# Dense gate table written by accumulating indirect DMA from GpSimd in place of ones-and-zeros matmuls

**Profiler page.** One profiled execution on the slowest core, in us unless ns is written; L12 is line 12 of the kernel. 1 busy time (PEld: TensorE's weight loads), 2 busy tenths in 40 slices (PEclk: granted clock), 3 DMA queues, 4 the chain that ended last, 5 costly groups with the idle time before them and its releaser, 6 DMA issues.

```text
span 2212.4 us, 32288 instructions
## 1 busy us (share of the span) xinstructions
PE 2127.7 (96%) x13760; PEld 1866.6 (84%) x13760; DVE 1475.1 (67%) x1847; ACT 828.9 (37%) x757; POOL 443.7 (20%) x348
## 2 busy tenths in 40 slices
PE   5799999999999999999999999999999999999996
PEld 0377788878999999999999999978888888888885
DVE  3336785553588787989895333446787777777667
ACT  0131452242333334454554333334344444343333
POOL 0000000000000000000000000075677776766000
PEclk8899999999999999999999999999999999999998
DMA  9987667767345555565666556587889888998751
GB/s 398 389 334 303 267 268 308 314 232 283 147 165 192 179 193 193 174 230 213 212 213 230 177 191 226 179 288 241 291 286 316 296 293 281 312 307 286 228 171 65
DMA packets 168000, 545.94 MB, mean 247 GB/s; under 512 B 29744, under 2 KB 79280, under 8 KB 129200
## 3 DMA queue, kind: packets, MB, share of 16 engines
q1 hardware_dynamic: 82288, 432.71, 54.8%
q10 hardware_dynamic: 72112, 75.83, 10.1%
q0 software_dynamic: 13456, 35.32, 4.4%
HBM read 503.66 MB, written 39.89 MB: 246 GB/s over the span
## 4 chain that ended last, share of the span: by engine, by line
PE 89%; DMA 6%; DVE 2%; ACT 1%; issue 1%; ACTq 0%; SPq 0%; DVEq 0%
PE ps L1571 16%; PE ps L1572 15%; PE ps L1577 15%; PE ps L1855 10%; PE ps L1856 10%; PE ps L1864 10%; DMA raw<-in_w_stream_dram 3%; PE ps L1611 3%; PE ps L1803 2%; PE ps L1651 2%; DMA x<-in_w_stream_dram 2%; PE ps L1652 2%; PE ps L1658 2%; ACT w_hi L1298 1%; DMA act_hi<-gelus 1%; DVE w_lo L678 1%
## 5 line engine op out<-in xcount | busy, mean ns | idle before, releaser
L678 DVE TENSOR_TENSOR w_lo<-raw,w_hi 128x2048 fp32r<-128x2048 f32 x308 | 705.0, 2289 | 396.6 <-ACT w_hi L1298 381.9
L1571 PE MATMUL ps<-act_hi,w_hi 128*128 128x288 f32 x2624 | 713.2, 300 | 1.1 <-ACT w_hi L1298 1.1
L1298 ACT ACTIVATE w_hi<-raw 128x2048 fp32r<-128x2048 f32 x308 | 588.5, 1911 | 321.7 <-DMA raw<-in_w_stream_dram 121.4
L1572 PE MATMUL ps<-act_lo,w_hi 128*128 128x288 f32 x2624 | 706.7, 296 | 0.0
L647 POOL DMA_INDIRECT rows<-in_w_stream_dram,csil x256 | 380.6, 1487 | 757.5 <-DVE gw_lo L1173 595.6
L1571 PEld LDWEIGHTS ps<-act_hi,w_hi 128*128 128x128 f32 x2624 | 494.9, 189 | 21.2 <-issue 20.9
L1572 PEld LDWEIGHTS ps<-act_lo,w_hi 128*128 128x128 f32 x2624 | 494.4, 188 | 0.3
L1855 PE MATMUL ps<-w_hi,gw_pl 128*128 128x512 f32 x1024 | 408.2, 399 | 5.0 <-ACT w_hi L1298 4.9
L1856 PE MATMUL ps<-w_hi,gw_lo 128*128 128x512 f32 x1024 | 406.5, 397 | 0.0
L1577 PE MATMUL ps<-act_hi,w_lo 128*128 128x288 f32 x2624 | 375.2, 295 | 0.0
L1577 PEld LDWEIGHTS ps<-act_hi,w_lo 128*128 128x128 f32 x2624 | 357.2, 188 | 0.1
(11 more groups left out here) (221 smaller groups left out, 1449.8 us busy)
## 6 DMA issues: line engine op xcount, KB each, us to landing
raw<-in_w_stream_dram SPq DMA_DIRECT2D x372, 1024.0 KB, 6.2
x<-in_w_stream_dram SPq DMA_DIRECT2D x32, 1024.0 KB, 7.8
gelus<-tail ACTq DMA_DIRECT2D x16, 1024.0 KB, 5.8
gates_dense<-mix ACTq DMA_DIRECT2D x16, 1024.0 KB, 8.1
act_lo<-gates_dense ACTq DMA_DIRECT2D x15, 1024.0 KB, 13.1
act_hi<-gelus ACTq DMA_DIRECT2D x15, 1024.0 KB, 16.1
mix<-in_w_stream_dram SPq DMA_DIRECT2D x4, 1024.0 KB, 8.8
rows<-in_w_stream_dram,csil POOLq DMA_INDIRECT x256, 6.6
```

The lines of the kernel that those rows point to most:

```text
L678: V.tensor_tensor(w_lo[:, s, :], raw_of(u), w_hi[:, s, :].bitcast(F), ALU.subtract).then_inc(lo_ready, 1)
L1298: nc.scalar.activation(w_hi[:, s, :], raw_of(u), ACT.Copy).then_inc(hi_ready, 1)
L1571: mm(bank(b, T), w_hi[:, s, w], act_hi[:, c, :], start=c == 0, stop=False)
L1572: n = mm(bank(b, T), w_hi[:, s, w], act_lo[:, c, :], start=False, stop=False)
```

**Timings so far.**

- time, median of 3 runs: 2211.73 us (2211.09 to 2213.39)
- profiled execution: 2214.28 us, span in the trace 2212.4 us
- granted clock, mean: 0.981 of full speed
- TensorE matmuls: 2127.7 us busy, 96% of the span
- VectorE: 1475.1 us, 67%
- ScalarE: 828.9 us, 37%
- GpSimd: 443.7 us, 20%
- DMA, mean over the span: 545.94 MB, 247 GB/s
- chain of waits that ended last: TensorE 89%, DMA 6%, VectorE 2%

**Reference program.**

```python
q = (hp @ wq).reshape(Tp, 8, 2, 128)
s = einsum('thpd,hpnd->thpn', q, keys)          # 2 x 128 scores for each head
s1, i1 = top_k(s[:, :, 0], 16)
s2, i2 = top_k(s[:, :, 1], 16)
cand = s1[..., :, None] + s2[..., None, :]
cidx = i1[..., :, None] * 128 + i2[..., None, :]
top, sel = top_k(cand.reshape(Tp, 8, 256), 16)
eidx = take_along_axis(cidx, sel)               # 128 expert numbers for each token
gates = softmax(top)
act = gelu(einsum('td,ted->te', h, eu[eidx]))
out = einsum('te,ted->td', gates * act, ev[eidx])
```

**Modification.** The gate table in HBM gets a layout by groups, is filled with zeros by 16 plain DMAs of 1 MB on SyncE's queue, issued with the weight loads of the query stage, and is then filled by 256 indirect DMAs of GpSimd, each of which adds 128 gates (one for each token of the tile, 4 bytes each) into their cells. VectorE computes the cells' numbers. A head of a tile waits for that tile's heads before it to have landed; the two tiles take turns. `pair_indices` moves from GpSimd to VectorE. `onehots`, `choice_out`, `dense_gates`, `transposes` and `gate_rows` go.

```diff
+        zeros = sb("zeros", [P, P])
...
+        spare = tail[:, DC * T:]
+        cell = spare[:, 0:2 * P].bitcast(I32).rearrange("p (i s) -> p i s", s=P)
+        gate_of = spare[:, 2 * P:4 * P].rearrange("p (i s) -> p i s", s=P)
         ROUTEN = 2 * 2048 + 2 * TD + DC * T + 2 * EG * TD
-        gates_dram = nc.dram_tensor("gates_dense", (NCH, P, P, TCH), F, kind="Internal").ap()
+        gates_dram = nc.dram_tensor("gates_dense", (NG, P, EG, TD), F, kind="Internal").ap()
+        gate_cells = gates_dram.rearrange("g p k (t o) -> (g p k t) o", o=1)
...
+            def clear_gates(g):
+
+                if g == 0:
+                    sp.wait_ge(zeros_ready, 1)
+                sp.dma_start(gates_dram[g].rearrange("p k t -> p (k t)").rearrange("p (a b) -> p a b", b=P),
+                             zeros[:, :].unsqueeze(1).to_broadcast([P, EG * TD // P, P])).then_inc(zero_out, 16)
+
+            clears = [u for u in ISSUES if u >= _q[2]][:NG]
             for u in ISSUES:
+                if u in clears:
+                    clear_gates(clears.index(u))
...
-            def pair_indices(i):
-
-                r, H = tile_shape(i)
-                pool.wait_ge(lists_ready, i * 2 + 2)
-                at_least(pool, cidx_used, i)
-                for a, n in PAIRS:
-                    o = sum(m for b, m in PAIRS if b < a)
-                    nc.gpsimd.tensor_tensor(cidx[0:r, 0:H, o:o + n], topf[0:r, 0:H, 0, a:a + 1].to_broadcast([r, H, n]),
-                                            topf[0:r, 0:H, 1, 0:n], ALU.add).then_inc(cidx_ready, 1)
-                nc.gpsimd.tensor_tensor(cidx[0:r, 0:H, NCAND - 8:], topf[0:r, 0:H, 0, 8:TOPK],
-                                        topf[0:r, 0:H, 1, 0:1].to_broadcast([r, H, 8]), ALU.add).then_inc(cidx_ready, 1)
-
-            for i in range(TT):
-                pair_indices(i)
+            def scatter_gates(i, h):
+
+                if h == 0:
+                    pool.wait_ge(sel_ready, i + 1)
+                at_least(pool, scattered[i], 16 * TOPK * h)
+                for s in range(TOPK * h, TOPK * (h + 1)):
+                    pool.indirect_dma_start(out=gate_cells,
+                                            out_offset=bass.IndirectOffsetOnAxis(ap=cell[:, i, s:s + 1], axis=0),
+                                            in_=gate_of[:, i, s:s + 1], in_offset=None, compute_op=ALU.add
+                                            ).then_inc(scattered[i], 16)
+
+            pool.wait_ge(zero_out, 16 * NG)
+            for h in range(3):
+                scatter_gates(0, h)
+            for h in range(3, HEADS):
+                scatter_gates(1, h - 3)
+                scatter_gates(0, h)
+            for h in range(HEADS - 3, HEADS):
+                scatter_gates(1, h)
...
+                dve.wait_ge(lists_ready, i * 2 + 2)
+                o = 0
+                for a, n in PAIRS:
+                    ch.done(V.tensor_tensor(cidx[0:r, 0:H, o:o + n], topf[0:r, 0:H, 0, a:a + 1].to_broadcast([r, H, n]),
+                                            topf[0:r, 0:H, 1, 0:n], ALU.add))
+                    o += n
+                ch.done(V.tensor_tensor(cidx[0:r, 0:H, o:], topf[0:r, 0:H, 0, 8:TOPK],
+                                        topf[0:r, 0:H, 1, 0:1].to_broadcast([r, H, 8]), ALU.add))
+                yield 2.0
...
+                ch.done(V.tensor_copy(sel[0:r, 0, 0:k], e2))
                 ch.done(V.tensor_copy(sel[0:r, 1, 0:k], e1))
                 yield 1.5
+                if i < TT - 1:
+                    cells(i)
+                    yield 1.5
+
+            def cells(i):
+
+                group, where = bposf[:, :, :].rearrange("p h k -> p (h k)"), eidx[:, :, :].rearrange("p h k -> p (h k)")
+                e1, e2 = eint[:, :].bitcast(I32), eint2[:, :].bitcast(I32)
+                if i == 0:
+                    link(V.tensor_tensor(sel[:, 2, :], ident[:, :], iota[:, :], ALU.mult))
+                    link(V.reduce_sum(token[:, 0:1], sel[:, 2, :], axis=AX.X))
+                    ch.done(V.tensor_scalar(token[:, 1:2], token[:, 0:1], float(P), None, ALU.add))
+                ch.wait()
+                link(V.tensor_scalar(e2, e1, 3, None, ALU.logical_shift_right))
+                ch.done(V.tensor_copy(group, e2))
+                link(V.tensor_scalar(where, sel[:, 0, :], float(EG * TD), token[:, i:i + 1], ALU.mult, ALU.add))
+                link(V.scalar_tensor_tensor(out=where, in0=sel[:, 1, :], scalar=float(TD), in1=where, op0=ALU.mult, op1=ALU.add))
+                link(V.scalar_tensor_tensor(out=where, in0=group, scalar=float((P - 1) * EG * TD), in1=where, op0=ALU.mult, op1=ALU.add))
+                link(V.tensor_copy(cell[:, i], where))
...
-            def choice_out(i):
-                r = P
-                dve.wait_ge(selT_done, i + 1)
-                link(V.tensor_copy(idT[:, :, i * P:i * P + r], bank(2 + i % 2, 3 * r).rearrange("p (j t) -> p j t", j=3)))
-                gate_left = idT[:, 2, i * P:i * P + r]
-                for j in range(2):
-                    link(V.tensor_copy(parts[:, j, i * P:i * P + r], gate_left))
-                    link(V.tensor_tensor(gate_left, gate_left, parts[:, j, i * P:i * P + r], ALU.subtract))
-                V.tensor_copy(parts[:, 2, i * P:i * P + r], gate_left).then_inc(idT_ready, 1)
-
-            wide = iota[:, :].unsqueeze(1).to_broadcast([P, BT, P])
-
-            def onehots(i):
-                s = i % 4
-
-                def col(j):
-                    return idT[:, j, BT * i:BT * i + BT].unsqueeze(2).to_broadcast([P, BT, P])
-                at_least(dve, gmm, 2 * (i - 3))
-                ch.done(V.tensor_tensor(one1[:, s], wide, col(0), ALU.is_equal))
-                hot = one2[:, s, 2 * BT:3 * BT]
-                link(V.tensor_tensor(hot, wide, col(1), ALU.is_equal))
-                for j in range(3):
-                    n = V.tensor_tensor(one2[:, s, j * BT:(j + 1) * BT], hot,
-                                        parts[:, j, BT * i:BT * i + BT].unsqueeze(2).to_broadcast([P, BT, P]), ALU.mult)
-                    if j < 2:
-                        ch.done(n)
-                n.then_inc(onehots_ready, 1)
-                made["ones", i] = now[0]
...
-                for i in range(TT - 1):
-                    yield from until(made["sel", i] + 2)
-                    choice_out(i)
-                    yield 1.4
-                dve.wait_ge(idT_ready, TT - 1)
-                for i in range(NBT):
-                    if i:
-                        yield from until(made["ones", i - 1] + 1)
-                    onehots(i)
-                    yield 4.4
-
             def gated(g, k):
                 par, tile = g % 2, g * EG + k
@@ -1164,8 +1156,7 @@
                     dve.wait_ge(gelu_in[par], 16 * (g // 2 + 1))
                 src = gel_in(g)
                 at_least(dve, gw_ready, tile - 1)
-                V.tensor_tensor(prod[:, k % 2, :].rearrange("p (c t) -> p c t", t=TCH), src[:, k, :].rearrange("p (c t) -> p c t", t=TCH),
-                                gates_of_group(g)[:, :, k * TCH:(k + 1) * TCH], ALU.mult).then_inc(prod_done, 1)
+                V.tensor_tensor(prod[:, k % 2, :], src[:, k, :], gates_of_group(g)[:, k, :], ALU.mult).then_inc(prod_done, 1)
...
-            def gate_rows(i):
-
-                c, h = i // 2 % 2, i % 2
-                if h == 0:
-                    at_least(act, stage_out[c], i // 4 * 16)
-                for q in range(2):
-                    act.wait_ge(gmm, i * 2 + q + 1)
-                    t0 = 8 * h + 4 * q
-                    nc.scalar.activation(stage[:, c, :, t0:t0 + 4].rearrange("p n t -> p t n"),
-                                         bank(4 + 2 * h + q).rearrange("p (t n) -> p t n", n=P),
-                                         ACT.Copy).then_inc(gcopied, 1)
-                if h == 1:
-                    act.wait_ge(gcopied, i * 2 + 2)
-                    act.dma_start(gates_dram[i // 2], stage[:, c, :, :]).then_inc(stage_out[c], 16)
-
             def load_gates(g):
-                act.dma_start(gates_of_group(g), gates_dram.rearrange("c p (g k) t -> g p c (k t)", k=EG)[g]
-                              ).then_inc(gate_in[g % 2], 16)
+                act.dma_start(gates_of_group(g), gates_dram[g]).then_inc(gate_in[g % 2], 16)
...
-                for i in range(NBT):
-                    if n == made["ones", i] + 2:
-                        gate_rows(i)
                 if n == GATE0_AT - 3:
-                    for c in range(2):
-                        act.wait_ge(stage_out[c], 16 * (NCH // 2))
+                    for i in range(TT - 1):
+                        act.wait_ge(scattered[i], 16 * HEADS * TOPK)
...
-            def transposes(t):
-                pe.wait_ge(sel_ready, t + 1)
-                at_least(pe, idT_ready, t - 1)
-                for j in range(3):
-                    n = nc.tensor.transpose(bank(2 + t % 2, P, j * P), sel[:, j, :], ident[:, :])
```

(74 more changed lines are left out.)

**Effect.** The edit saved 0.85% of the run time.

The changed kernel takes 2193.87 us (median of 4, 2188.5 to 2201.06) against 2211.9 us (median of 4, 2211.09 to 2213.39): a ratio of 0.9915, 95% interval 0.9897 to 0.9933. It is faster by 18 us; 38 us were forecast. The time lies inside the stated range of 2158 to 2212 us, at about half of the forecast gain.

What follows compares the result with a forecast made beforehand. TensorE was taken to bound the expert stages, busy 99.96 of 100 us. From 2212 us, 48 us came off for the removed work, 8 us for zeros and 2 us for adding DMAs went on: 2174 us, between 2158 and 2212 us.

Steps and rivals of the forecast that it cites:

- The gain from the matmuls: Dense gates, first expert stage: removing 768 small matmuls of 59 ns saves 45 us, 48 us with transposes and small waits.
- the term for the zeros: Query stage: 16 MB of zeros on the weights' queue, 32 MB in at least 80 us, cost 8 us of waits.
- 2 us were charged: First expert stage: small packets of the 256 adding DMAs load DMA engines that have room of 0.4, costing 2 us.
- their slack: First expert stage: adding DMAs, about 380 us in all, finish about 150 us before the table is wanted at about 1290 us.
- The way to a slower time: Adding DMAs take over 3 us each, table about 160 us late, kernel about 2330 us; slower had chance 0.14.

**Why the prediction was right in direction and wrong in size.**

The main cause of the measured outcome: the change saves 52.6 us in the first expert stage, by the matmuls that go, and gives most of it back, about 36 us, to its own 16 stores of zeros in the query stage, behind which the weight loads of the same queue come too late. With the 16 stores moved to the first expert stage and nothing else altered, the kernel took 2157.37 us instead of 2193.87 us; with the stores alone added to the kernel before, it took 2245.44 us instead of 2210.74 us.

- The gain from the matmuls was read rightly. The prediction took 48 us off for 768 small matmuls of 59 ns, six transposes and some waits. The first expert stage got 52.6 us shorter: TensorE's busy time in it fell from 878.6 us to 830.2 us, which is 48.4 us, and its idle time from 5.5 us to 1.2 us. The stretches of that stage, before and after, from the end of the last query's copy (length, busy time and count of TensorE's matmuls, of its weight loads, of VectorE, ScalarE and GpSimd, then granted clock, DMA share, GB/s):

```profile
573.55:1457.60 884.05, 878.55 (x7014) 874.48 (x7015) 617.76 (x864) 363.51 (x349) 25.86 (x40) 1.00 0.56 195
611.10:1442.50 831.40, 830.19 (x6239) 829.65 (x6240) 438.05 (x733) 303.20 (x285) 490.54 (x269) 1.00 0.63 187
```

- The step that failed is the term for the zeros. The prediction set 32 MB of weights and zeros at some 400 GB/s, 80 us, against about 75 us of TensorE's work, and charged 8 us of waits for weights. The stores cost about 36 us by the kernel's time without them in that stage (in the profiled execution 4.5 us before the third query unit and 33.0 us from there on), and 34.7 us when they were added alone to the kernel before. What was wrong in it is the rate. Some 400 GB/s was the fastest seen in the trace, and it belonged to loads in packets of several KB (432.71 MB in 82288 packets on that queue before). The stores take their packets from a source row of 128 zeros, 512 bytes, and with them the full DMA engines moved 317 to 319 GB/s. The 32 blocks are 33.6 MB, and at 318 GB/s they take 106 us; the 16 stores were in fact issued over 106 us (452.0 to 557.7 us). An estimate from these rows, 106 us less the 75 us of work, gives 31 us where 8 us stood.
- The same loss read from the chain of waits: the weights come in order on one queue, among the stores. One query unit and one unit of the conditioning with their two stores needed 4 MB, 13.2 us, where TensorE has work for 7.6 us. Six such steps lose 6 x 5.6 = 34 us, beside 33.0 us measured.
- That the packet was to blame for most of it is shown: from a source row of 2048 bytes the same stores moved at 393 to 397 GB/s with the loads, and the kernel took 2168.81 us instead of 2193.87 us. What is left against 2157.37 us, 11 us, is what the same bytes cost in that stage at this rate, 4.6 us before the third query unit and 6.5 us behind it, so that the 8 us charged were near for the rate that was assumed. The Trainium skill, DMA: Bandwidth & Descriptors, Specifications, gives 512 bytes and more as the transfer that reaches the line rate; this case's traces do not agree for a store from SBUF to HBM mixed with loads, since 512-byte packets gave 319 GB/s and 2 KB packets 397 GB/s. The same table has a limit of about 358 GB/s for HBM per core, worked out there as half of what the stack of two cores gives; this kernel on one core moved 393 to 397 GB/s, above it.
- Two smaller misses went the kernel's way: the first expert stage gave 52.6 us where 48 us were forecast, and the adding DMAs cost nothing where 2 us were charged. Without these 6.6 us the measured gain would have been smaller still.
- The waits cost a little more through the clock. In the query stage of the changed kernel the granted clock was 0.91 and 0.87 of full speed in stretches of 40 us, where it had been 1.00. In one such place, after a gap of 4.08 us, matmuls that otherwise follow each other every 133 ns came every 240 ns, for some 3 us. The rows below are from the changed kernel's timeline of TensorE (start, us, line, count, idle before):

```profile
526.79 0.37 PE L1543 MATMUL ps<-act_hi,w_hi 128*128 128x288 f32 x1 [4.08 <-ACT w_hi L1289]
527.00 0.29 PE L1544 MATMUL ps<-act_lo,w_hi 128*128 128x288 f32 x1
...
527.68 0.44 PE L1543 MATMUL ps<-act_hi,w_hi 128*128 128x288 f32 x1
...
528.64 0.44 PE L1543 MATMUL ps<-act_hi,w_hi 128*128 128x288 f32 x1
528.88 0.44 PE L1544 MATMUL ps<-act_lo,w_hi 128*128 128x288 f32 x1
529.12 0.44 PE L1543 MATMUL ps<-act_hi,w_hi 128*128 128x288 f32 x1
```

- 288 columns in 240 ns are the lower level, 1.2 GHz; the distance of 133 ns belongs to 2.4 GHz. It set in 0.9 us after the engine had begun to work again (527.68 beside 526.79) and lasted to about 531.0 us. How much of the 33 us is the clock was not measured apart; since a step of the chain is 13.2 us, of which 12.3 to 13.0 us are loading, a faster clock alone would hardly have shortened it.
- The adding DMAs cost nothing on the path, as forecast (2 us were charged). With them left out the kernel took 2161.71 us, beside 2157.37 us with them, both with the zeros in the first expert stage. But their slack was read too generously: the prediction had about 150 us left before the gate table is wanted. They took 575 us from the first issue to the last (752 to 1327 us), 2.2 us each instead of 1.5 us: 1.54 us in the median for one that nothing disturbs, 0.30 us between two, some 0.3 us in the mean beside VectorE's work, and 24 us in all in waits, 20 of them for earlier gates to land and 4 for the second tile's picks. The table was first read at 1353 us, so that 26 us were left to the last issue, less the time that it took to land (4.2 us in the median, in the kernel with larger packets).
- The way to a slower time, adding DMAs of over 3 us each, did not come. It was nearer than the forecast made it: 26 us more over 256 DMAs, 0.1 us each, and ScalarE would have waited for the table.

**What to carry to other kernels.**

Price a bulk store by the stretch it is issued into and by its packets: what is free is the DMA time that the stretch leaves until its next weights must land, at the rate that packets of this size reach, and not the kernel's mean or its fastest slice. The size of a row in the source sets the packet also where the destination is contiguous, so a source broadcast from a small tile of zeros is a slow store. When a saving on the bounding engine comes out at half, compare the stages one by one between the two traces: here one had gained all that was forecast and another, where no computation had changed, had lost it.

**What the runs showed of the hardware.**

An indirect DMA of GpSimd that adds 128 values of 4 bytes into HBM kept GpSimd 1540 ns in the median and 1855 ns in the mean, with 0.30 us between two. In a steady stretch every third took 2.40 us. The rows are from the kernel with the zeros in the first expert stage, first GpSimd's timeline, then VectorE's:

```profile
1268.31 2.40 POOL L635 DMA_INDIRECT gates_dense<-tail  x1 [0.30 <-issue]
1271.01 1.54 POOL L635 DMA_INDIRECT gates_dense<-tail  x1 [0.31 <-issue]
1272.86 1.54 POOL L635 DMA_INDIRECT gates_dense<-tail  x1 [0.30 <-issue]
1274.70 2.40 POOL L635 DMA_INDIRECT gates_dense<-tail  x1 [0.30 <-issue]
```

```profile
1267.00 2.29 DVE L684 TENSOR_TENSOR w_lo<-raw,w_hi 128x2048 fp32r<-128x2048 f32 x1 [4.10 <-ACT w_hi L1289]
1273.39 2.29 DVE L684 TENSOR_TENSOR w_lo<-raw,w_hi 128x2048 fp32r<-128x2048 f32 x1 [4.10 <-ACT w_hi L1289]
```

The long one is the one that starts while VectorE's subtraction of 2.29 us runs (1268.31 after 1267.00, 1274.70 after 1273.39). It ends 1.42 us after the subtraction (1270.71 beside 1269.29, 1277.10 beside 1275.68). The one from 1271.01 us runs beside nothing, and the one from 1272.86 us is already under way when a subtraction starts at 1273.39 us; both take 1.54 us. Of the 256 adding DMAs of that trace 88 start inside such a subtraction, and each of the 88 ends 1.41 to 1.43 us after it. From 900 us on, these are 62 of 179, with 2.40 us in the mean, and the other 117 take 1.54 us, though a subtraction begins during 60 of them. So the DMA seems to wait for the subtraction's end when the subtraction came first, and not when it came second. The Trainium skill, GPSIMD Engine Reference, Key points, says that GpSimd shares its SBUF interfaces with VectorE and contends with instructions that have two SBUF inputs; the subtraction has two, and the rows agree: 0.86 us more for the DMA, and no longer duration for VectorE (2293 ns without the DMAs, 2294 ns with them). That the subtraction is the cause was not tried by an experiment.
